# Two folded weight slabs of an adaLN gate, moved from the token mixer to the norms behind the output projection

**Trace summary.** One profiled execution on the slowest core, in us unless ns is written; L12 is line 12 of the kernel. 1 busy time (PEld: TensorE's weight loads), 2 busy tenths in 40 slices (PEclk: granted clock), 3 DMA queues, 4 the chain that ended last, 5 costly groups with the idle time before them and its releaser, 6 DMA issues.

```text
span 458.1 us, 5644 instructions; the slowest of 8 cores (450.6 to 458.1 us)
## 1 busy us (share of the span) xinstructions
PE 401.7 (88%) x2152; PEld 215.0 (47%) x2152; DVE 225.6 (49%) x572; ACT 144.7 (32%) x238; POOL 90.2 (20%) x118
## 2 busy tenths in 40 slices
PE   0565999899889978999987989999997799999994
PEld 0513758675666644866633454545443223332531
DVE  2599989996399976320033142222322204434721
ACT  4723044713350114372345233544021221110210
POOL 2682049945200002521140000002100000000000
PEclk9976999999989998999999899999999799999999
DMA  7999424728852449343399999999999579999600
GB/s 215 329 327 340 139 89 161 271 92 269 214 167 93 185 141 317 92 133 143 122 320 322 343 336 349 346 346 362 262 322 343 220 251 319 348 335 328 256 0 23
DMA packets 17098, 109.59 MB, mean 239 GB/s; under 512 B 2320, under 2 KB 2464, under 8 KB 4784
## 3 DMA queue, kind: packets, MB, share of 16 engines
q1 hardware_dynamic: 14560, 103.03, 66.6%
q0 software_dynamic: 1920, 5.27, 4.4%
q10 hardware_dynamic: 592, 0.94, 0.8%
HBM read 107.38 MB, written 1.58 MB: 238 GB/s over the span
## 4 chain that ended last, share of the span: by engine, by line
PE 60%; DMA 11%; POOL 4%; DVE 3%; issue 1%; ACT 1%; SPq 1%; ACTq 0%; DVEq 0%; POOLq 0%
PE bank L1443 57%; DMA h_hi<-panels 5%; DMA u_dram<-r_u 2%; DMA r_u<-u_dram 2%; DMA ring<-panels 2%; PE bank L1931 1%; POOL r_u L588 1%; POOL r_kv L570 1%; POOL r_kv L571 1%; PE bank L1543 1%; PE bank L1861 1%; SPq L505 1%; POOL r L575 1%; DVE ring_r L484 1%; POOL r L576 0%
## 5 line engine op out<-in xcount | busy, mean ns | idle before, releaser
L1443 PE MATMUL bank<-ring,r_s 128*128 128x512 f32 x96 | 43.5, 599 | 5.2 <-DMA ring<-panels 3.8
L1443 PE MATMUL bank<-h_hi_r,highs_r 128*128 128x512 f32 x80 | 34.0, 425 | 6.3 <-DVE h_lo_r L1098 5.1
L1443 PE MATMUL bank<-ring,r 128*64 128x512 f32 (+4 forms) x160 | 35.5, 559 | 0.0
L1405 DVE TENSOR_SCALAR r_s<-bank,cols_sb 128x64 f32<-128x64 f32 x44 | 12.1, 337 | 44.4 <-PE bank L1443 44.2
L1443 PE MATMUL bank<-h_lo_r,highs_r 128*128 128x512 f32 x80 | 32.7, 409 | 0.0
L1443 PE MATMUL bank<-h_hi_r,ring_r 128*128 128x512 f32 x80 | 32.7, 408 | 0.0
L1443 PEld LDWEIGHTS bank<-ring,r_s 128*128 128x128 f32 x96 | 17.6, 190 | 28.6 <-issue 21.5
L639 ACT ACTIVATE r<-bank 128x512 f32<-128x512 f32 (+1 forms) x28 | 15.6, 601 | 47.4 <-PE bank L1443 29.3
L1443 PE MATMUL bank<-highs_r,h_hi_r 128*128 128x512 f32 (+1 forms) x72 | 28.6, 398 | 0.0
L1543 PE MATMUL bank<-ident,r 128*128 128x128 f32 x44 | 9.1, 394 | 22.0 <-DVE r L1024 16.5
L484 POOL TENSOR_TENSOR ring_r<-ring,highs_r 128x2048 fp32r<-128x2048 f32 x3 | 13.8, 4599 | 71.1 <-ACT highs_r L639 71.1
(11 more groups left out here) (364 smaller groups left out, 755.5 us busy)
## 6 DMA issues: line engine op xcount, KB each, us to landing
ring<-panels SPq DMA_DIRECT2D x55, 1024.0 KB, 10.5
highs<-panels SPq DMA_DIRECT2D x10, 1024.0 KB, 14.8
h_hi<-panels SPq DMA_DIRECT2D x10, 1024.0 KB, 14.4
h_lo<-panels SPq DMA_DIRECT2D x10, 1024.0 KB, 14.3
r<-panels SPq DMA_DIRECT2D x8, 1024.0 KB, 12.9
r_kv<-panels SPq DMA_DIRECT2D x3, 1024.0 KB, 10.5
r<-x SPq DMA_DIRECT2D x4, 512.0 KB, 9.4
u_dram<-r_u POOLq DMA_DIRECT2D x1, 1024.0 KB, 10.6
```

The lines of the kernel that those rows point to most:

```text
L1405: ts(cb[:, t % 2, r], turned(t)[:, b, s, 2:2 + OWN], col("conv_w", 2 * 2 * NF + ch), col("conv_b", ch), ALU.mult, ALU.add).then_inc(conv_0, 1)
L1443: ins = pe.matmul(dst, w, moving, start=start, stop=stop, **kw)
```

**Starting point.**

| | us |
|---|---|
| median of 3 runs | 461.2 (460.94 to 462.88) |
| profiled execution, its own time | 459.82 |
| its span on core 2, the slowest | 458.1 |
| spans of the cores | 450.6 to 458.1 |
| TensorE busy | 401.7 (88%) |
| VectorE busy | 225.6 (49%) |
| ScalarE busy | 144.7 (32%) |
| GpSimd busy | 90.2 (20%) |
| moved by DMA | 109.59 MB, 239 GB/s in the mean |

**Reference program.**

```python
def adaln(c, w, b):
    m = jax.nn.silu(c) @ w + b
    shift, scale, gate = jnp.split(m[:, None, :], 3, axis=-1)
    return shift, scale, gate

def reference(x, c, ...):
    shift, scale, gate = adaln(c, mix_mod_w[l], mix_mod_b[l])
    h = rmsnorm(x, mix_pre_g[l]) * (1.0 + scale) + shift
    y = token_mixing(h, ...)      # input projection, sparse attention, S5, gated linear attention, merge, w_out
    x = x + gate * rmsnorm(y, mix_post_g[l])
    shift, scale, gate = adaln(c, ffn_mod_w[l], ffn_mod_b[l])
    h = rmsnorm(x, ffn_pre_g[l]) * (1.0 + scale) + shift
    y = conv_ffn(h, ...)          # w_up, causal convolution of 3 taps, gelu(g) * val, w_down
    x = x + gate * rmsnorm(y, ffn_post_g[l])
```

**Change tried.** The slabs f6 and f7 leave the gv slab and the heads. Their four panels are loaded after those of the output projection and before those of up, and multiplied behind the output projection, f6 into `slow` and f7 into bank 6. ScalarE copies f6's rows between its two pairs of squares, and f7's before the up projection. TensorE adds the rows behind the first half unit of up; ScalarE copies both results after the first unit's copies; VectorE does bias and gain for these two rows after the second convolution. GpSimd sends the first two rows of grow as before and the last two when they are ready; the bias and gain of the last two are loaded again (`rows_late`). The slots of all late panels move with the order.

```diff
-          ("gkq", 2), ("gv", 2), ("f5", 2), ("f6", 2), ("gr", 2), ("gl0", 2), ("f7", 2), ("gl1", 2), ("gl2", 2),
-          ("gl3", 2), ("gl4", 2), ("gl5", 2), ("glu", 2), ("branch", 6), ("out", 4), ("up", 22), ("down", 11), ("end", 0))
+          ("gkq", 2), ("gv", 2), ("f5", 2), ("gr", 2), ("gl0", 2), ("gl1", 2), ("gl2", 2),
+          ("gl3", 2), ("gl4", 2), ("gl5", 2), ("glu", 2), ("branch", 6), ("out", 4), ("f6", 2), ("f7", 2), ("up", 22), ("down", 11), ("end", 0))
...
-    opened = {21: HIGH_SLOTS + 2, 22: HIGH_SLOTS + 3, 29: HIGH_SLOTS + 4}
+    opened = {19: HIGH_SLOTS + 2, 20: HIGH_SLOTS + 3, 27: HIGH_SLOTS + 4}
...
-SLOW = count_up([("mod", 1)] + [(f"{name}{i}", 1) for i in range(FOLDS) for name in ("rows", "fold")] + [("pv", 1)])
+SLOW = count_up([("mod", 1)] + [(f"{name}{i}", 1) for i in range(FOLDS - 2) for name in ("rows", "fold")] +
+                [("pv", 1), ("rows6", 1), ("fold6", 1), ("fold7", 1)])
...
+        rows_late = r_u[P // 2:P, 1024:2048].rearrange("p (i n) -> p i n", i=2)
...
-            pool.wait_ge(grow_ready, 1)
-            for i in range(4):
-                pool.dma_start(grow_dram[i:i + 1, :], grow[32 * i:32 * i + 1, :]).then_inc(grow_out, 16)
+            def grow_to_dram(norm):
+                pool.wait_ge(grow_ready, norm + 1)
+                for i in (2 * norm, 2 * norm + 1):
+                    pool.dma_start(grow_dram[i:i + 1, :], grow[32 * i:32 * i + 1, :]).then_inc(grow_out, 16)
+
+            grow_to_dram(0)
             pool.wait_ge(pv_done, 1)
             pool.dma_start(xown, x[TILE:T, :]).then_inc(xown_here, 16)
+            pool.wait_ge(grow_out, 32)
+            for i in range(2):
+                pool.dma_start(rows[:, 0, BW * i:BW * i + BW], grow_dram[i:i + 1, :].broadcast_to([P, BW])).then_inc(grow_wide, 16)
+            pool.wait_ge(merged_ready, 2)
+            pool.dma_start(rows_late, rows_in[P // 2:P]).then_inc(rows_here, 16)
+            grow_to_dram(1)
             pool.wait_ge(grow_out, 64)
...
-            rows_copy(6)
             acc_read(act, ACC["gr"])
             act.activation(sr, acc(ACC["gr"])[:, :], ACT.Sigmoid).then_inc(r_sig, 1)
-            folded(6)
...
-            filler = {0: ("gl0", "rows7", "kt"), 1: ("gl1", "f7"), 2: ("gl2",), 3: ("gl3", "gelu"), 4: ("gl4", "o"),
+            filler = {0: ("gl0", "kt"), 1: ("gl1",), 2: ("gl2",), 3: ("gl3", "gelu"), 4: ("gl4", "o"),
...
             root(32, 0)
+            rows_copy(6)
             act.wait_ge(y_sq, 2)
             squares(None, 40)
...
+            rows_done(act, 7)
+            copy(gemv[:, 1], bank[6][:, :], rows7_copied)
             for u in range(UNITS):
                 if u:
                     gelu(2 * u - 2)
                 up_copy(u)
+                if u == 0:
+                    folded(6)
+                    folded(7)
...
-                    slow_copied(dve, SLOW["fold7"])
+                    slow_copied(dve, SLOW["fold5"])
                     dve.wait_ge(rows_here, 16)
-                    st.do(tt_(grow[:, :], grow[:, :], rows_add, ALU.add))
+                    half = slice(0, P // 2)
+                    st.do(tt_(grow[half, :], grow[half, :], rows_add[half], ALU.add))
...
+                if t == 1:
+                    half = slice(P // 2, P)
+                    slow_copied(dve, SLOW["fold7"])
+                    dve.wait_ge(rows_here, 32)
+                    st.do(tt_(grow[half, :], grow[half, :], rows_late[:, 0], ALU.add))
+                    st.settle()
+                    tt_(grow[half, :], grow[half, :], rows_late[:, 1], ALU.mult).then_inc(grow_ready, 1)
                 if t:
                     gated_product(t - 1)
+            dve.wait_ge(grow_wide, 64)
...
-                elif tt % 2:
-                    rows_of(5 + half, tt // 2)
+                elif tt % 2 and half == 0:
+                    rows_of(5, tt // 2)
...
             tokens(ACC["gr"], PAN["gr"], h_own, NK, BW, every, True)
-            folded(6)
...
-            filler = {0: ("gl0", "rows7", "kt"), 1: ("gl1", "f7", "gatt"), 2: ("gl2", "kv"), 3: ("gl3",),
+            filler = {0: ("gl0", "kt"), 1: ("gl1", "gatt"), 2: ("gl2", "kv"), 3: ("gl3",),
...
+            for i in (6, 7):
+                if i == 6:
+                    slow_copied(pe, SLOW["pv"])
+                else:
+                    side_copied(pe, s_use(HA - 1))
+                for half in range(2):
+                    gemv_panel(PAN[f"f{i}"] + half, slow if i == 6 else bank[6])
             for i in range(2):
                 pe.wait_ge(h2_norm, i + 1)
                 turn(ACC["h2T"] + i, h2n[:, BW * i:BW * i + BW], 4)
...
                     up_half(u, half)
+                    if u == 0 and half == 0:
+                        slow_copied(pe, SLOW["rows6"])
+                        pe.wait_ge(rows7_copied, 1)
+                        for i in range(2):
+                            mm(slow[64 + 32 * i:65 + 32 * i, :], ones[:, 0:1], gemv[:, i], True, True, slow_done)
```

More of the change, by code:

```diff
@@ L89 @@
 SLOTS = HIGH_SLOTS + 5
-EARLY_SLOTS = {PAN[name] + i: s[i] for names, s in ((("iq",), (3,)), (("u", "f0", "f1", "f2", "f3", "f4", "gkq", "f5", "f6", "gr"), (1, 2)),
+EARLY_SLOTS = {PAN[name] + i: s[i] for names, s in ((("iq",), (3,)), (("u", "f0", "f1", "f2", "f3", "f4", "gkq", "f5", "gr"), (1, 2)),
                                                     (("k", "v", "q", "gv"), (0, 3))) for name in names
@@ L370, in build_program @@
         grow_out, grow_wide = sem("grow_out"), sem("grow_wide")
+        rows7_copied = sem("rows7_copied")
         merge_t, merged_ready = sem("merge_t"), sem("merged_ready")
@@ L620, in _ @@
             pool.dma_start(r_s5[:, 0:1024].rearrange("p (i n) -> p i n", i=2), rows_in).then_inc(rows_here, 16)
-            pool.wait_ge(grow_ready, 1)
-            for i in range(4):
-                pool.dma_start(grow_dram[i:i + 1, :], grow[32 * i:32 * i + 1, :]).then_inc(grow_out, 16)
+            def grow_to_dram(norm):
[3 more added lines that the diff above has]
+            grow_to_dram(0)
             pool.wait_ge(pv_done, 1)
             pool.dma_start(xown, x[TILE:T, :]).then_inc(xown_here, 16)
+            pool.wait_ge(grow_out, 32)
[4 more added lines that the diff above has]
+            grow_to_dram(1)
             pool.wait_ge(grow_out, 64)
             for i in range(2):
-                pool.dma_start(rows[:, 0, BW * i:BW * i + BW], grow_dram[i:i + 1, :].broadcast_to([P, BW])).then_inc(grow_wide, 16)
                 pool.dma_start(rows_2[OWN * i:OWN * i + OWN, :], grow_dram[2 + i:3 + i, :].broadcast_to([OWN, BW])
@@ L869, in _ @@
                         gl_gate(int(part[2]))
[L870 to L873, removed]
                     else:
@@ L1290, in gla @@
                 elif part == "gates":
-                    slow_copied(dve, SLOW["fold7"])
+                    slow_copied(dve, SLOW["fold5"])
                     dve.wait_ge(rows_here, 16)
-                    st.do(tt_(grow[:, :], grow[:, :], rows_add, ALU.add))
+                    half = slice(0, P // 2)
+                    st.do(tt_(grow[half, :], grow[half, :], rows_add[half], ALU.add))
                     st.settle()
-                    tt_(grow[:, :], grow[:, :], rows_mul, ALU.mult).then_inc(grow_ready, 1)
+                    tt_(grow[half, :], grow[half, :], rows_mul[half], ALU.mult).then_inc(grow_ready, 1)
                 elif part == "sum":
@@ L1378, in _ @@
             dve.wait_ge(xown_here, 16)
-            dve.wait_ge(grow_wide, 64)
+            dve.wait_ge(grow_wide, 32)
             inverse_rms(32, 0, True)
@@ L1831, in values @@
                 if pair == 0:
-                    slow_copied(pe, SLOW["fold7"])
+                    slow_copied(pe, SLOW["fold5"])
                 for d in range(2):
@@ L1847, in _ @@
                 for part in filler.get(i, ()):
[L1848 to L1854, removed]
+                    gla(part)
                 if i >= 2 and i % 2 == 0:
@@ L1938, in _ @@
                     up_half(u, half)
+                    if u == 0 and half == 0:
[3 more added lines that the diff above has]
+                            mm(slow[64 + 32 * i:65 + 32 * i, :], ones[:, 0:1], gemv[:, i], True, True, slow_done)
                     if u:
                         turn_step(2 * u - 2 + half)
-            slow_copied(pe, SLOW["pv"])
+            slow_copied(pe, SLOW["fold7"])
             for j in range(NF // 2):
```

**Estimate beforehand.** Bound by TensorE work plus waits for panels queued in order up to the heads, then norm chain, then TensorE. -10.6 - 2.8 + 1.0 + 0.1 = -12.3 us: 447.5, or 448.9 by the median; said 448.0, range 445 to 453.

**Outcome.** New time over old: 0.969, so faster.

The changed kernel takes 447.85 us in the median (447.14 to 448.51), the kernel before 461.2: a ratio of 0.969 (0.9649 to 0.973), 13.4 us less, where 448.0 was predicted. Medians are over all executions of a kernel, ranges and ratios leave out those in which one die was slower than the other at a lower clock; without its one such execution (457.62 us) the changed kernel's median is 447.5. The profiled execution took 448.51 us, its span 446.8 on core 7 (core 2 before).

The account below looks back on a forecast made before the run.

Parts of the forecast that it names:

- Front, 10.6: gv slab to gl1 and the heads: f6's and f7's work, panel waits and lower clock leave, 10.6 us; bounds 9.0 to 11.6.
- gl1's wait: Front: the 1.88 us wait for gl1's first panel goes, as it comes some 17 us earlier, wanted about 8 us earlier.
- The y gap: Before y's transposes: TensorE waits about 0.9 us for ScalarE's copy of y, so f6's panels give 0.97, not 1.94.
- e3: Front: VectorE's result that kt needs, after ScalarE's sigmoid of gr; predicted at 239.0, kt at 240.9, cover 1.9 us.
- ScalarE's squares: Norms: the copy of f6's rows delays the squares of x1 by 0 to 0.3 us, taken as 0.1.
- Idle in the norms: Behind the output projection: four panels take 3.9 us of TensorE's 5.43 us idle, leaving about 1.5 us.
- The clock, 2.8: Norms into up: full clock kept for the transposes and first half unit, gaining 2.8 us; range 0 to 2.8.
- the first rival: Norms: the clock falls anyway after 1.5 us of idle, so 2.8 is not gained: 451 us; chance 0.17.
- Two rows of ones, 1.0: Up projection: two rows of ones in different strips cost 0.95 to 1.9 us on TensorE's path, taken as 1.0.
- Transfers, no cost: Ahead of up's first panel: the four moved panels are in by 327, wanted at 341, so no cost.
- The second rival: Heads: a new wait takes part of the front's gain; with half of 10.6 lost, 453 us; chance 0.12.
- the third: Second half: the transfer stream sets it, four panels cost 12.2 us in front of up; 459 to 461; chance 0.05.

Follow-up runs that it names:

- the work put back: Changed kernel with TensorE's work of f6 and f7 added again in the front, on data already in SBUF, without transfers: 451.95 us, ratio 0.9816.
- The late burst alone: Changed kernel, but gr's second panel and all behind it are issued only when the gv slab is done, no copies: 449.01 us, ratio 0.9725.
- its repeat: The changed kernel, unaltered, run once more on the chip of the next run: 447.75 us, ratio 0.9695.
- the filled gap: Kernel before, with sixteen extra matmuls in the norms on data already in SBUF, results unread: 459.58 us, ratio 0.997.
- the transfers put back: Changed kernel, gr's second panel onward issued after the gv slab, two HBM-to-HBM panel copies between gl0's and gl1's loads: 460.68 us, ratio 1.0001.
- the first experiment: Changed kernel, but f6's and f7's panels multiplied behind up's first half unit, rows of ones behind the second: 452.16 us, ratio 0.9808.
- the three with the rows of ones in the norms: Changed kernel, rows of ones moved into the norms: 446.01 us; also y's transposes between gr's halves: 447.59 us, run again 446.11.

**Why the prediction was right, and where its steps were off.**

The time came out as predicted, by the two mechanisms named; several sizes were off. That the median lies within 0.2 us of 448.0 is in part luck: by the stretches, from core 2 before to core 7 after, the change gave 13.1 us where the sum had 12.3, and the profiled execution itself took 448.5, not 447.5, since core 7 reached A 1.8 us later than core 2 had (203.62 against 201.81). The working by its steps:

- **Front, 10.6.** On core 2, for which it was worked out, 11.3. The work was predicted at 4.8 (f6's 0.97, f7's 1.94, two rows of ones) and measured at 4.75 in the kernel with it put back. The waits and the clock were predicted at 5.8 and came to 6.6: gl1 gave 1.77 instead of 1.6, and each of the three waits delayed TensorE by 0.16 to 0.26 us more than the idle time shown before it (before against the kernel with the work put back, by starts of rows). The other cores had longer waits, up to 9.6 us, which the sum on one core couldn't hold: core 2 was the slowest by its late start at A, not by its front, and of the cores close behind it three had a front of 60 to 62 us. The two profiled executions differ by 11.3 us, which is the 13.1 of the stretches less the 1.8 at A; the medians' 13.4 is of executions whose stretches were not traced.
- **gl1's wait.** "Some 17 us earlier" was put down to the order of the list and to the five panels together. From A, the panel came 20.6 us earlier (from 48.8 to 28.2 us behind A). The late burst alone brings no wait at gl1, so f7's two panels ahead are the reason, by elimination, and the burst's start is not.
- **The y gap.** Predicted at 0.9, measured 0.78; with a panel put back it is gone. kt's cover held at 1.8 us for the 1.9 predicted (e3 ends at 240.9, kt starts at 242.6).
- **ScalarE's squares.** Predicted at 0.1, measured 0.
- **Idle in the norms.** Predicted at 1.5, measured 1.85, because in the norms, one behind the other, a panel takes 0.87 us and not the 0.97 of the earlier trace rows.
- **The clock, 2.8.** A term that differs by core: 2.6 on core 2 (20.92 against the 18.31 of full clock), 1.3 on cores 0, 5 and 6. The changed kernel still loses 1.6 on a core now and then, so the first rival isn't wrong but rare: in the profiled executions with about 1.85 us of idle time (after and its repeat, the filled gap, the work put back, the transfers put back, the late burst) 8 of 48 cores fell, of those with 5.43 us (before and the first experiment) 16 of 16, and of those with 0.25 to 0.41 us (the three with the rows of ones in the norms) 0 of 24. The sentence that the default is the throttled state, in the Trainium skill (TensorE: Matmul & The Clock Gate, Part 1: The HAM clock gate), fits the 16 of 16. The exact reason why one core falls and its neighbours don't stays open.
- **Two rows of ones, 1.0.** Measured 0.96 by the rows and 0.86 by the stretch, and they run at once.
- **Transfers, no cost.** Right for the change: nothing waits in up or down, the panels issued from 299 to 347 us land in 7.2 to 18.3 us (median 10.7); the longest is 1.4 us over that of the earlier trace rows. The second rival is excluded too (B to C is the same), and the third (D to E is the same: nothing is handed back to waits). The lead for up's seventh half unit, put at 18 us, is 22.7. But the prediction read the lead only there, and it is least at the end of down, where the change took it from 17.3 on core 2 to 13.2 on core 7 (8.9 on core 0). The Trainium skill (DMA: Bandwidth & Descriptors, Specifications) was quoted against the change with 358 GB/s as a core's limit. Of the stretches above, those of 3.5 us and more agree with it (353 GB/s at most); two short ones, of 1.8 and 1.0 us, show 382 and 418, which is above it. The change moves bytes and adds none, so the estimate from that figure had no hold on it; where bytes grow, by four copies, the stream came 21 to 24 us later and 10 us of that reached the time.

**What to carry to other kernels.**

Work in strips that has its data early can be put into the wait of a norm chain: it is hidden there, and it keeps TensorE's clock for what comes next. Taking it out of a stretch that waits for transfers in a fixed order can be worth more than its own duration (here 4.75 us of work in 11.3 to 14.4). Read the stretch on every core, not on the slowest alone. Before moving loads to another place, read from the trace by how much the panels behind them land ahead of their use, down to the place where that lead is least; here it is the end of the down projection and not the start of up.

**What the runs showed of the hardware.**

- A 1 MB copy from HBM to HBM, with all eight cores loading weights, took 14 to 33 us from issue to landing (six copies) and moved the stream behind it by about 6 us, against 3.3 for a load of the same size.
- With no transfer waited for, a stretch repeats to 0.02 us on all cores and in all runs (A to B in the changed kernel, its repeat and the kernel with panels outside the norms: 47.29 on 23 of 24 cores, 47.31 on the other), while the time at which the cores of one run reach A differs by 7 to 11 us.
- Two matmuls of one output column in different strips take 0.96 us for 512 columns together, as one did alone (0.95 in the earlier trace rows).
